# Modulation tiles placed beside the first projection, first heads of the second attention in the last steps of the first, and copies put ahead in each attention step

**Profile.** How to read it: one execution, slowest core, us unless ns; L and a number is a source line. 1 busy time by engine, 2 the same in 40 slices (tenths; PEclk the granted TensorE clock), 3 DMA queues, 4 the chain that set the end, 5 groups by cost and what they waited for, 6 DMA issues and landing times.

```text
span 1595.1 us, 25028 instructions
## 1 busy us (share of the span) xinstructions
PE 1491.4 (93%) x9440; PEld 1244.1 (78%) x9440; DVE 860.5 (54%) x1957; ACT 670.8 (42%) x1345; POOL 592.7 (37%) x349
## 2 busy tenths in 40 slices
PE   5999989888888999999889999987999999999998
PEld 4788877776777878888778889965788788877887
DVE  4568386655555155952642699047320599717312
ACT  3323365544445353325643424457423422336332
POOL 1223335900003563446724444421334444430244
PEclk9999999998999999999999999999999999999999
DMA  9412213331112342331003322300123223210222
GB/s 326 118 49 65 67 53 94 97 104 33 36 28 94 106 138 74 93 96 63 2 27 96 93 89 88 103 27 28 41 93 102 80 93 101 98 53 2 96 90 92
DMA packets 103717, 128.60 MB, mean 81 GB/s; under 512 B 10608, under 2 KB 63792, under 8 KB 103600
## 3 DMA queue, kind: packets, MB, share of 16 engines
q1 hardware_dynamic: 103600, 127.01, 25.7%
HBM read 124.90 MB, written 2.10 MB: 80 GB/s over the span
## 4 chain that ended last, share of the span: by engine, by line
PE 83%; DVE 10%; issue 3%; ACT 3%; DMA 1%; SPq 1%; POOL 0%; DVEq 0%; ACTq 0%
PE psum L1049 20%; PE psum L1051 20%; PE psum L1050 20%; PE psum L1295 5%; PE psum L1238 4%; PE psum L1005 2%; DVE nmax L2104 2%; PE psum L1217 2%; PE psum L1271 1%; PE psum L1152 1%; PE psum L1349 1%; PE psum L1331 1%; DVE psum L2058 1%; PE psum L1274 1%; PE psum L1272 1%
## 5 line engine op out<-in xcount | busy, mean ns | idle before, releaser
L2367 POOL TENSOR_TENSOR wlo<-wraw,whi 128x1024 fp32r<-128x1024 f32 (+4 forms) x181 | 413.0, 2282 | 673.6 <-ACT whi L1451 670.6
L1451 ACT ACTIVATE whi<-wraw 128x1024 fp32r<-128x1024 f32 (+4 forms) x181 | 181.3, 1002 | 466.1 <-PE psum L1051 459.9
L1049 PE MATMUL psum<-whi,h2h 128*128 128x512 f32 (+2 forms) x800 | 309.5, 387 | 2.5 <-DVE h2l L1962 1.5
L1051 PE MATMUL psum<-whi,h2l 128*128 128x512 f32 (+2 forms) x800 | 305.2, 381 | 0.0
L1050 PE MATMUL psum<-wlo,h2h 128*128 128x512 f32 (+2 forms) x800 | 304.6, 381 | 0.0
L1049 PEld LDWEIGHTS psum<-whi,h2h 128*128 128x128 f32 x800 | 150.3, 188 | 28.4 <-issue 2.7
L1051 PEld LDWEIGHTS psum<-whi,h2l 128*128 128x128 f32 x800 | 150.2, 188 | 26.9
L1050 PEld LDWEIGHTS psum<-wlo,h2h 128*128 128x128 f32 x800 | 150.4, 188 | 24.9
L1049 PE MATMUL psum<-whi,hTh 128*128 128x512 f32 (+2 forms) x372 | 140.1, 376 | 3.3 <-DVE hTl L1962 2.4
L1051 PE MATMUL psum<-whi,hTl 128*128 128x512 f32 (+2 forms) x372 | 136.0, 366 | 0.0
L1050 PE MATMUL psum<-wlo,hTh 128*128 128x512 f32 (+2 forms) x372 | 135.9, 365 | 0.0
(11 more groups left out here) (386 smaller groups left out, 2966.1 us busy)
## 6 DMA issues: line engine op xcount, KB each, us to landing
wraw<-mod_w_in SPq DMA_DIRECT2D x32, 512.0 KB, 3.7
wraw<-w_in_odd_in SPq DMA_DIRECT2D x32, 512.0 KB, 3.4
wraw<-cd_w_in_in SPq DMA_DIRECT2D x24, 512.0 KB, 3.6
wraw<-w_in_even_in SPq DMA_DIRECT2D x20, 512.0 KB, 3.8
wraw<-ab_w_out_in SPq DMA_DIRECT2D x16, 512.0 KB, 3.7
wraw<-w_ple_gate_in SPq DMA_DIRECT2D x16, 512.0 KB, 3.9
mod_w_even<-mod_w_in SPq DMA_DIRECT2D x8, 512.0 KB, 10.4
wraw<-ab_w_in_in SPq DMA_DIRECT2D x8, 512.0 KB, 8.1
```

Source lines behind the costliest of these rows:

```text
L1049: eng.matmul(dst, a[0], ww[0], start=first, stop=False)
L1051: mm = eng.matmul(dst, a[1], ww[0], start=False, stop=last_)
L1451: eng.activation(hi_of(u)[:, :, 0:w], wraw[:, u["id"] % RAW, :, 0:w], ACT.Copy).then_inc(*to("split_hi", u["id"]))
L2367: eng.tensor_tensor(lo_of(u)[:, :, 0:w], wraw[:, u["id"] % RAW, :, 0:w], f32(hi_of(u)[:, :, 0:w]), ALU.subtract)\
```

**Starting point.**

- time, median of 3 runs: 1596.64 us (1595.21 to 1598.48)
- the profiled execution: 1596.9 us, span 1595.1 us
- TensorE busy: 1491.4 us, 93% of the span
- VectorE, ScalarE, GpSimd busy: 54%, 42%, 37%
- chain of waits: TensorE 83%, VectorE 10%, issue 3%, ScalarE 3%

**Reference program.**

```python
# D_MODEL = 1024, SEQ = 512 rows of x, CTX_LEN = 256 rows of ctx, DEPTH = 2
def adaln(x, mod):
    shift, scale, gate = jnp.split(mod, 3, axis=-1)
    return rmsnorm(x) * (1.0 + scale) + shift, gate

def first_block(x, c, ctx, c_ctx, mod_w, mod_b, ab_w_in, ...):
    for i in range(DEPTH):
        mod = (silu(c) @ mod_w[i] + mod_b[i])[:, None, :]      # 3072 numbers for x
        mod_c = silu(c_ctx) @ mod_w[i] + mod_b[i]              # and 3072 for ctx
        ...                                                    # ab_layer, then cd_layer

def ab_layer(x, xc, mod, mod_c, w_in, w_out, ...):
    h, gate = adaln(x, mod)
    hc, gate_c = adaln(xc, mod_c)
    qa, ka, va, qb, kb, vb, g = heads_ab(h @ w_in, ...)        # the first projection, then up projections
    qac, kac, vac, qbc, kbc, vbc, gc = heads_ab(hc @ w_in, ...)
    oa = joint_dense_attention(qa, ka, va, kac, vac)           # "mla": 8 heads, width 96
    ob = joint_dense_attention(qb, kb, vb, kbc, vbc)           # "gqa": 8 heads, 2 key heads, width 64
    mix = jnp.concatenate([oa, ob], axis=-1) * jax.nn.silu(g)
    x = x + gate * (mix @ w_out)
    ...                                                        # the same for ctx
```

**Change tried.** The 32 modulation tiles leave the raw weight buffers and the attentions. They are loaded into the rows of `x` (`rx`, free once the first normalised rows stand), four at a time, and two of them are made beside each of the units 4 to 19 of `in1`: the products after the first and third tile of output, the turns after the second and fourth. ScalarE now makes both copies of a tile (the row and, with the bias, the column), between its splits. Turned heads are spread differently over the steps of the attentions, the first heads of `mla` stand one by one in the last eight steps of `gqa`, the spreading of the first gate moves from `mla` to `gqa`, and in each step the copies of turned probabilities come ahead of the exponentials (ScalarE) and of the mixing and the reciprocals (VectorE), with ScalarE's bank turned first. In `win` the convolution's copies move to other steps, and GpSimd makes `out2`'s first splits one mix earlier or later (not shown).

```diff
-        def mod_stage(name, parts):
-            stage(name, [((io["mod_w"][i][:, m * P:(m + 1) * P], [0], "silu_c", ("dve", "mod")),
-                          dict(split=False, slabs=KT)) for i, m in parts])
-            for c, (i, m) in zip(ST[name], parts):
-                c["layer"], c["tile"], c["banks"] = i, m, [7]
+        MOD = [(0, m) for m in range(16, 24)] + [(1, m) for m in range(24)]
+        LAST_GATE = [7, len(MOD) - 1]
+        def mod_tile(n_):
+            return rx[:, n_ % 4, :].rearrange("p (k m) -> p k m", k=KT)
+        def mod_row(n_):
+            return rx[:, NX, n_ % 2 * P:(n_ % 2 + 1) * P]
+        def mods_beside(n_):
+            return (2 * n_ - 8, 2 * n_ - 7) if 4 <= n_ < 4 + len(MOD) // 2 else ()
...
                       proj(win2[:, 2304:2816], XT, "hT", ("act", "win_z"), form="col"),
...
-        last_of_mod = [ST["modb"][7], ST["modb"][-1]]
...
-            return (("product", "turn")[r], ST["modb"][n_]) if r < 2 and n_ < len(ST["modb"]) else None
-        spread_at = {("mla", 3): (0, 0, 0), ("mla", 9): (0, 0, 1), ("mla", 15): (0, 1, 0), ("mla", 21): (0, 1, 1),
+        spread_at = {("gqa", 5): (0, 0, 0), ("gqa", 7): (0, 0, 1), ("gqa", 9): (0, 1, 0), ("gqa", 21): (0, 1, 1),
                      ("win", 3): (1, 0, 0), ("win", 9): (1, 0, 1)}
         lhs_of = {"hT": (hTh, hTl, 0), "h2": (h2h, h2l, 0), "cT0": (cTh, cTl, 0), "cT2": (cTh, cTl, 2), "pT": (pTh, pTl, 0)}
...
                     first = next(j for j, a in enumerate(heads) if a // 2 == h // 2 - 1)
-                when = max(nxt, first)
+                    before = sum(q_[1] // 12 == need // 12 for q_ in preps[:preps.index(p_)])
+                    when = first + (3 * before // 2 if name == "mla" else 2 + 2 * before)
+                    if name == "win":
+                        when = max(nxt, first + 1)
+                else:
+                    when = max(nxt, first)
                 when = min(when, need - 1)
                 at_.setdefault(when, []).append(p_)
                 nxt = when + (2 if name in STACKED else 1)
...
                     for p_ in prep_times(name)[-1][slice(*where[place])]]
-        def next_heads(name, j):
...
+        def preps_at(name, j):
+            n_ = j - (len(units_of(name)) - 8)
+            if name == "gqa" and n_ >= 0:
+                return [("mla", p_) for p_ in prep_times("mla")[-1][n_:n_ + 1]]
+            return [(name, p_) for p_ in prep_times(name).get(j, [])]
         def prep_bank(name, p_):
             first = [q_[0] for q_ in prep_times(name)[-1]]
-            if p_[0] not in first or name == "fox":
+            if p_[0] not in first or name not in BEFORE:
                 return 7
-            n_ = first.index(p_[0])
-            return (7, 6)[n_ % 2] if name in BEFORE else n_ % 4
+            return (7, 6)[first.index(p_[0]) % 2]
...
-                        eng.wait_ge(*at("unit_used", before["id"]))
-                    else:
-                        eng.wait_ge(*at("split_lo", before["id"]))
+                    eng.wait_ge(*at("split_lo", u["id"] - RAW))
                 src = c["w"][u["k0"] * P:(u["k0"] + u["slabs"]) * P, :].rearrange("(k p) n -> p k n", p=P)
                 load(raw_of(u), src, f"load_w{s}", u["id"])
...
                 load(dst, src, "load_small", i)
             nsmall[0] = len(small)
-            for c in ST["in1"][1:]:
-                for u in c["units"]:
-                    weights(u)
-            stage_weights("up", "modb")
+            first_two = [u for n_ in ("in1", "up") for c in ST[n_] for u in c["units"]]
+            for m, u in enumerate(first_two[4:], 4):
+                weights(u)
+                if m == 6:
+                    eng.wait_ge(*at("rows_act", ("rows", "1", XT[-1])))
+                    eng.wait_ge(*at("vector", ("rows", "1", CT[-1])))
+                for n_ in mods_beside(m - 2):
+                    if n_ >= 4:
+                        eng.wait_ge(*at("mod_product", n_ - 4))
+                    i, k = MOD[n_]
+                    load(mod_tile(n_), io["mod_w"][i][:, k * P:(k + 1) * P].rearrange("(k p) n -> p k n", p=P), f"load_mod{n_ % 4}", n_)
             for u in ahead_of("out1"):
                 weights(u)
...
                             continue
+                        if c in ST["in1"] and n_ < 4 and mods_beside(u["id"]):
+                            (modulation_tile, turn_modulation)[n_ % 2](mods_beside(u["id"])[n_ // 2])
                         for group in groups[n_:n_ + 1] if n_ < n_tiles - 1 else groups[n_:]:
                             turn_group(*group)
...
-            def modulation_unit(c):
-                b, u = c["banks"][0], c["units"][0]
-                eng.wait_ge(*at(f"load_w{u['id'] % RAW}", u["id"]))
-                bank_free(b)
-                w_ = raw_of(u)
+            def modulation_tile(n_):
+                eng.wait_ge(*at(f"load_mod{n_ % 4}", n_))
+                bank_free(7)
                 for k in range(KT):
                     q = 32 * (k % 4)
-                    mm = eng.matmul(psum[q:q + 32, b, 0:P], silu_pad[:, k, :], w_[:, k, :], start=k < 4, stop=k >= 4)
-                mm.then_inc(*to("unit_used", u["id"]))
-                reader[b] = ("mod_rows", c["name"])
-            def turn_modulation(c):
-                b = c["banks"][0]
-                eng.wait_ge(*at("mod_rows", c["name"]))
-                bank_free(b)
-                eng.matmul(psum[:, b, 0:2], mod_row[:, :], sel[:, :], start=True, stop=True).then_inc(*to("mod_turned", c["name"]))
-                reader[b] = evac_of(c["name"], 0)
+                    mm = eng.matmul(psum[q:q + 32, 7, 0:P], silu_pad[:, k, :], mod_tile(n_)[:, k, :], start=k < 4, stop=k >= 4)
+                mm.then_inc(*to("mod_product", n_))
+                reader[7] = ("mod_rows", n_)
+            def turn_modulation(n_):
+                eng.wait_ge(*at("mod_rows", n_))
+                bank_free(7)
+                eng.matmul(psum[:, 7, 0:2], mod_row(n_), sel[:, :], start=True, stop=True).then_inc(*to("mod_turned", n_))
+                reader[7] = ("mod_columns", n_)
             def spread_gate(i, s, j):
-                eng.wait_ge(*at("evac_dve", (last_of_mod[i]["name"], 0)))
...
                     col = modc[:, i, 16 + 4 * j + k, s:s + 1].broadcast_to([P, P])
...
                 nb0 = first_blocks(name, units_of(name)[i][1])
-                for b0, b1, bk in ((0, nb0, 4), (nb0, nb, 5)):
+                for b0, b1, bk in ((0, nb0, 4), (nb0, nb, 5))[::-1 if name in COLUMNS else 1]:
...
                     bank_free(bk)
...
                         mm.then_inc(*to("scores", (name, j)))
-                    for p_ in preps.get(j, []):
-                        prep(name, p_)
+                    for what in preps_at(name, j):
+                        prep(*what)
                     if j in KEEP.get(name, {}):
                         keep_clock(KEEP[name][j])
                     if (name, j) in LEAD_COLUMNS:
...
                         reader[6] = ("mixed", (name, m))
-                    beside = modb_at(name, j)
-                    if beside is not None and beside[0] == "product":
-                        modulation_unit(beside[1])
-                    elif beside is not None and beside[0] == "turn":
...
                 for m, (name, i, n_, u) in enumerate(flat):
                     if u not in done:
                         split_hi(u)
+                    if names[0] == "in1":
+                        for k in mods_beside(m - 1):
+                            mod_columns(k)
                     if m > 0:
                         turns(*flat[m - 1][:3])
                         if n_ == 0:
...
                 t = units_of(name)[j][1]
-                eng.wait_ge(*at("probs_turned", (name, j, int(len(blocks_of(name, t)) > first_blocks(name, t)))))
+                last_part = 0 if name in COLUMNS else int(len(blocks_of(name, t)) > first_blocks(name, t))
+                eng.wait_ge(*at("probs_turned", (name, j, last_part)))
...
                         spread(*spread_at[name, j - 1])
-                    for p_ in preps.get(j, []):
-                        prep(name, p_)
+                    for what in preps_at(name, j):
+                        prep(*what)
+                    if 2 <= j < len(units) + 2:
+                        copy_probs(name, j - 2, turned_probs(name, j - 2), (name, (j - 5) // 2) if j >= 5 else None)
                     if j < len(units):
                         if j >= 3:
                             probs_free(name, j - 3)
                         exponentials(name, j, probs(name, j))
-                    if 2 <= j < len(units) + 2:
-                        copy_probs(name, j - 2, turned_probs(name, j - 2), (name, (j - 5) // 2) if j >= 5 else None)
-                    beside = modb_at(name, j)
-                    if beside is not None and beside[0] == "product":
-                        mod_rows(beside[1])
-                    for what in next_heads(name, j):
```

(82 more changed lines are left out.)

**Predicted.** TensorE bounds the touched stages: full in the first projection, about 13% of each step waiting in the first attention. Terms +30 - 30 + 8 - 12 - 4 - 4 - 1 + 2 = -11 us gave 1585 us, range 1567 to 1603.

**After the run.** New time over old: 0.978, so faster.

The changed kernel takes 1562.6 us (median, 1560.86 to 1562.76) beside 1597.4 us for the kernel before: a ratio of 0.978, with a 95% interval from 0.977 to 0.980. The forecast had the sign, but a third of the size.

What follows compares the result with a forecast made beforehand.

Steps and rivals of the forecast that it cites:

- the sign: Whole kernel: faster by 11 us, at 1585 us; chances 0.70 faster, 0.09 the same, 0.21 slower.
- the term for the copies: Attentions: TensorE's wait for bank 4's copy, 8.7 us over nine times, falls by half as copies come earlier, -4 us.
- the window attention: Window attention: the change may give 1 us there.
- The exchange of the tiles: 32 tiles' TensorE work: 30 us leaves the attentions and comes back in full in the projection, which pays 38 with stalls.
- stalls in the projection: First projection: TensorE waits at the turn for the modulation row behind six queued ScalarE evacuations, +8 us.
- The 12 us for bank 7: Attentions: modulation and turned heads no longer share bank 7, so their waits on each other go, -12 us.
- The seam: Between first and second attention: the second's first heads leave it, -4 us.
- The rival for a slower kernel: Attentions: VectorE and ScalarE set the pace; 10 us less than 30 come back, projection pays 38; 1604 us; slower 0.21.

**Why the prediction was wrong.**

**The main cause of the measured gain is the order of work inside a step of the attentions, which the forecast priced at about 5 us.** In a step TensorE turns (transposes) the probabilities of two steps ago into PSUM banks 4 and 5; VectorE copies bank 4 and ScalarE bank 5. The new order puts both copies ahead of other work and turns bank 5 first. Changed alone on the kernel before, it took the time from 1596.0 to 1558.3 us (ratio 0.978 [0.975, 0.980]), as much as the whole change; put back alone in the changed kernel, it gave 1596.7 us, no faster than before. All other parts together are worth nothing that these runs can show.

The clock is not that cause. In the changed kernel the granted clock is 0.99 to 1.00 in each of the three attentions with the new order and with the old one, and with the old one they take 32.8 us longer, TensorE being idle for 50.5 us in them and not 22.0. On the kernel before, part of the gain did come with more clock: TensorE was granted 0.96 and 0.95 in the first two attentions before, 1.00 and 0.96 with the order changed alone, and of the 25.4 us by which they shortened 17.4 are idle time and 8.0 busy time.

**The step that failed is the term for the copies.** The forecast took one row of TensorE's recorded waits, 8.7 us for VectorE's copy of bank 4 between 40 and 480 us, halved it, and added 1 us for the window attention; the order measured some 36 us. Three things were wrong in that. First, the row was one of several for the same copy. Over the whole of the first two attentions (228.3 to 516.9 us) the trace of the kernel before has (us in total, times, longest)

```profile
PE psum L1238 <- DVE prT L2115: 12.1, 13, 1.5
...
PE psum L1238 <- DVE rx L2115: 1.8, 2, 0.9
```

and in the window attention, under other buffer names,

```profile
PE psum L1238 <- DVE win_prT L2115: 3.8, 5, 1.0
PE psum L1238 <- DVE gate L2115: 3.0, 4, 0.9
PE psum L1238 <- DVE gains L2115: 2.1, 3, 0.9
```

That is 22.8 us in all, and the window attention, for which 1 us was forecast, shortened by 7.9 us. Second, these waits did not halve: with the order changed alone they fell to 2.2 us (1.4 in the first two attentions, 0.8 in the window attention). Third, and most of all, ScalarE's side was not priced: with ScalarE's order and the turn order put back in the changed kernel, and VectorE's copies left ahead, the kernel took 1589.0 us (ratio 0.997 [0.996, 0.998]), so these two carry some 29 of the 36 us, although the recorded waits name VectorE. The timeline of the window attention before shows one step (start us, duration us, engine, line, what; in brackets the idle time and what ended it; TensorE's turn, then VectorE, then ScalarE):

```profile
772.37 0.62 PE L1238 MATMUL psum<-ident,win_pr 128*128 128x128 f32 x4
...
773.38 0.29 DVE L2128 TENSOR_TENSOR rz<-psum,rz 128x128 f32<-128x128 f32 x1
...
773.99 0.40 DVE L2115 COPY win_prT<-psum 128x256 f32<-128x256 f32 x1
```

```profile
773.62 0.17 ACT L1593 ACTIVATE psum<-nsink 128x1 f32<-128x1 f32 x1 [1.86 <-DVE nmax L2107]
773.83 0.80 ACT L1597 ACTIVATE cq<-psum,nmax 128x641 f32<-128x641 f32 x1
...
774.61 0.37 ACT L1612 ACTIVATE win_prT<-psum 128x256 f32<-128x256 f32 x1
```

The probabilities are turned by 773.0 us. ScalarE stands idle for 1.86 us for the next step's extreme, makes the exponentials, and copies at 774.61; VectorE copies at 773.99, behind the mixing and the reciprocal. After the change, a step of the same attention reads

```profile
765.28 0.63 PE L1236 MATMUL psum<-ident,cq 128*128 128x128 f32 x4
...
765.73 0.38 ACT L1607 ACTIVATE gate<-psum 128x256 f32<-128x256 f32 x1 [0.23 <-PE psum L1236]
...
766.29 0.42 DVE L2100 COPY gate<-psum 128x256 f32<-128x256 f32 x1
```

and ScalarE's copy is under way 0.45 us after the turn began, in the time in which ScalarE used to wait; before, it began 2.24 us after. The late copy closed a loop that the forecast did not see: the exponentials of a step wait for its extreme, that for the scores, those (in TensorE's order) for the turn and product before, and these for a copy that stood behind the exponentials of the step before. The copy ahead of the exponentials cuts the loop. The loop as a whole is read from the program; the runs show its parts. The turn order counts as well: with ScalarE's copy ahead and bank 4 still turned first, the kernel before gave only 0.996 [0.994, 0.997], and ScalarE waited 36.2 us for the turns of bank 5; with bank 5 first, VectorE's order old and the rest of the change in place, the ratio was 0.984 [0.983, 0.986]. Whether the turn order still matters once VectorE's copy is ahead too was not run. The Trainium skill, page "PSUM — Partial Sum Buffer", section "Engine vs sequencer instructions", says that the queues of ScalarE and VectorE are strictly first in, first out, and that matmuls start in program order. For ScalarE the trace agrees: its copy, which could have started at 773.0 us, came 1.6 us later, behind the exponentials.

**The exchange of the tiles was sized nearly rightly on both sides, but its gain on waits was not there.** The forecast had 30 us leaving the attentions and 38 us arriving in the projection; the tiles moved alone took 32.2 us off the attentions and lengthened the projection by 34.0 us. The estimate of 8 us for stalls in the projection was too high: with 29.5 us of tile work in 34.9 us, some 5 us are left, and no wait for a tile's row is recorded there. The 12 us for bank 7, shared by tiles and heads, did not come: the tiles moved alone made the kernel 4 us slower (1.003 [1.002, 1.004]). The 12.9 us of idle time ahead of the tiles vanished, but that ahead of the turns of probabilities grew from 15.4 to 24.2 us, 19.1 of it ended by VectorE's copies, and TensorE's idle time in the two attentions stayed where it was (38.8 us beside 39.6).

**The seam** between the two attentions, priced at 4 us, showed no gain: with the first heads put back there, the kernel took 1563.2 us, ratio 0.980 [0.978, 0.982], beside 0.978 [0.977, 0.980] for the whole change. The two attentions together took 228.0 us with them there and 228.8 without; a few us can't be excluded.

**The rival for a slower kernel**, that VectorE and ScalarE set the pace of the attentions once the tiles are gone, so that only 20 us come back, did not hold: moving the tiles alone brought 32.2 us back. It gave nothing net because the projection took 34.0 and TensorE's idle time did not fall. With the copies ahead, TensorE is busy for 39.14 of 40 us in the second attention.

**The sign was right in part by luck.** Of the forecast's net 11 us, 5 were the copies and the window attention; the other 6, from bank 7, the seam and the exchange, did not show.

**What to carry to other kernels.**

In a loop where each engine works through a fixed list, look for work that is ready but stands behind work that waits: here the place of two copies of 0.4 to 0.6 us, and the order of the banks they read, were worth some 36 us over 128 steps. A price taken from one row of recorded waits is too small: the rows for the same copy under all its buffer names and in every stage came to 22.8 us here, where the one row had 8.7. A row's name is not the cause either: the waits named VectorE's copy, and VectorE's order was worth 7 to 9 us. Read every stage with the same loop, and all the engines of one step in the timeline. Moving work out of a stage that idles into one that is full is no gain by itself, and the waits that go with it can reappear at the next join.

**What the runs showed of the hardware that was not expected.**

Behind the seam, the kernel before ran at TensorE's lower clock level (half of 2.4 GHz) for more than 8 us although TensorE was soon busy again (windows: us, busy us of PE, PEld, DVE, ACT, POOL, granted clock, DMA share, GB/s):

```profile
372.00:376.00 4.00, 1.71 (x24) 1.36 (x22) 2.97 (x6) 1.73 (x4) 0.00 (x0) 0.87 0.01 2
376.00:380.00 4.00, 2.98 (x16) 2.01 (x9) 1.28 (x2) 1.08 (x3) 0.00 (x0) 0.50 0.45 131
380.00:384.00 4.00, 3.98 (x19) 3.97 (x20) 1.60 (x4) 2.02 (x6) 0.00 (x0) 0.50 0.00 0
```

The fall came in a stretch in which TensorE was busy for 1.71 of 4 us. It looked like the cause of the attentions' long time, and was not the main one: the kernel with the order changed alone still had a low stretch behind the seam (0.87 from 360 to 400 us) and was as fast as the whole change, and the changed kernel with the old order put back was granted 0.99 to 1.00 in its attentions and was as slow as the kernel before.
